# One product of the block's token weights, spread over the four row groups by VectorE

**Profile.** One profiled execution on the slowest core, in us unless ns is written; L12 is line 12 of the kernel. 1 busy time (PEld: TensorE's weight loads), 2 busy tenths in 40 slices (PEclk: granted clock), 3 DMA queues, 4 the chain that ended last, 5 costly groups with the idle time before them and its releaser, 6 DMA issues.

```text
span 862.7 us, 25553 instructions
## 1 busy us (share of the span) xinstructions
PE 747.8 (87%) x11303; PEld 584.9 (68%) x11303; DVE 334.5 (39%) x919; ACT 199.6 (23%) x404; POOL 2.6 (0%) x22
## 2 busy tenths in 40 slices
PE   3899998998887897768998999999787999888665
PEld 3487786687665776647676888668575788666544
DVE  0468697551631121111224599821531222112012
ACT  2232213402411221102122633140341122121100
POOL 1000000000000000000000000000000000000000
PEclk9899998899799999989998999998899999999898
DMA  9999999045899999999999460096679993999995
GB/s 352 378 390 391 387 381 392 5 157 217 312 410 421 415 426 415 425 417 420 422 373 366 156 216 1 5 404 276 227 316 414 426 386 147 424 418 421 415 425 233
DMA packets 70671, 284.25 MB, mean 329 GB/s; under 512 B 3520, under 2 KB 11840, under 8 KB 62016
## 3 DMA queue, kind: packets, MB, share of 16 engines
q1 hardware_dynamic: 70592, 283.05, 83.2%
HBM read 281.99 MB, written 1.05 MB: 328 GB/s over the span
## 4 chain that ended last, share of the span: by engine, by line
PE 76%; DMA 13%; issue 5%; SPq 3%; DVE 2%; ACT 1%; DVEq 0%
PE ps L992 17%; PE ps L1009 9%; PE ps L792 7%; PE ps L882 6%; PE ps L973 6%; DMA ring<-w_down 4%; PE ps L645 4%; PE ps L573 4%; DMA ring<-w_up 4%; DMA lent_mixer<-w_gate 3%; PE ps L1002 3%; DMA ring<-w_dqkv 3%; PE ps L862 3%; SPq L468 2%; PE ps L937 2%
## 5 line engine op out<-in xcount | busy, mean ns | idle before, releaser
L992 PE MATMUL ps<-ring,work 128*32 128x128 f32 x5440 | 175.3, 283 | 52.2 <-issue 27.6
L992 PEld LDWEIGHTS ps<-ring,work 128*32 128x32 f32 x5440 | 160.1, 114 | 67.7 <-issue 50.0
L1785 DVE TENSOR_TENSOR work<-ps,work 128x128 f32<-128x128 f32 x47 | 13.7, 291 | 220.3 <-PE ps L992 220.3
L1217 ACT ACTIVATE work<-ps 128x128 f32<-128x128 f32 x47 | 13.0, 277 | 360.9 <-PE ps L992 360.9
L973 PE MATMUL ps<-work 32*128 32x256 f32 x816 | 64.9, 424 | 8.9 <-issue 5.9
L1217 ACT ACT_TABLE_LOAD x47 | 60.3, 1283 | 0.9
L1525 DVE SCALAR_TENSOR_TENSOR work<-work,vecs 128x256 f32<-128x256 f32 x142 | 59.5, 478 | 0.8
L882 PE MATMUL ps<-hT,ring 128*128 128x256 f32 x256 | 56.1, 380 | 0.0
L973 PEld LDWEIGHTS ps<-work 32*128 32x128 f32 x816 | 40.2, 194 | 23.3 <-issue 19.3
L882 PEld LDWEIGHTS ps<-hT,ring 128*128 128x128 f32 x256 | 48.4, 190 | 8.5 <-issue 2.0
L1009 PE MATMUL ps<-ring,work 128*32 128x256 f32 x736 | 46.3, 386 | 3.5 <-DMA ring<-w_down 2.4
(11 more groups left out here) (290 smaller groups left out, 901.9 us busy)
## 6 DMA issues: line engine op xcount, KB each, us to landing
ring<-w_up SPq DMA_DIRECT2D x32, 2048.0 KB, 21.8
ring<-w_gate SPq DMA_DIRECT2D x27, 2048.0 KB, 20.2
ring<-ada_w SPq DMA_DIRECT2D x24, 2048.0 KB, 16.2
ring<-w_down SPq DMA_DIRECT2D x17, 2048.0 KB, 22.6
lent_tokens<-w_down SPq DMA_DIRECT2D x10, 2048.0 KB, 22.2
lent_mixer<-w_down SPq DMA_DIRECT2D x5, 2048.0 KB, 18.0
lent_mixer<-w_gate SPq DMA_DIRECT2D x5, 2048.0 KB, 16.9
ring<-pw SPq DMA_DIRECT2D x8, 1024.0 KB, 13.5
```

The source lines that it names most:

```text
L992: ins = mm(PS[BLK * q:BLK * q + BLK, i, 0:P], hgb[:, k, :], w[:, k, q * P:(q + 1) * P], start=(k == 0), stop=(k == KD - 1))
L1217: A(sg, PS[:, 0, 0:P], ACT.Silu).then_inc(silu_done[l], 1)
```

**Timings so far.**

| | before |
|---|---|
| time, median of 3 runs | 861.4 us |
| the profiled execution's own time | 864.5 us |
| its span | 862.7 us |
| PE busy | 747.8 us (87%) |
| DVE busy | 334.5 us (39%) |
| granted TensorE clock, mean | 0.938 |
| L1002 PE, x752 | 32.7 us busy, 288 ns each |
| L1789 DVE, x47 | 22.7 us busy, 484 ns each |
| L1777 DVE in 300 to 400 us, x10 | 2.9 us busy, 3.6 us idle before ("issue") |
| share of the chain that ended last, L992, L1009, L973, L1002 | 17%, 9%, 6%, 3% |
| L1009 groups in that chain, 397 to 463 us | 9 |
| L1009 groups in that chain, 640 to 733 us | 12 |

**Computes.**

```python
def moe_ffn(h, gates, w_gate, w_up, w_down):
    out = jnp.zeros_like(h)
    for e in range(N_EXPERTS):          # 16; h is 256 x 1024
        a = jax.nn.silu(h @ w_gate[e]) * (h @ w_up[e])      # 1024 -> 512
        out = out + gates[..., e:e + 1].astype(h.dtype) * (a @ w_down[e])
    return out
...
for i in range(DEPTH):                  # 2
    ...
    gates = route(h, router_w, router_bias)
    x = x + gate2 * moe_ffn(h, gates, moe_w_gate[i], moe_w_up[i], moe_w_down[i])
```

**Patch.** TensorE makes the matrix of the weights once, in partitions 0 to 31 of PSUM bank 0. VectorE writes it, masked, four times, to the four groups of 32 partitions of `wpb`. The copy of the next block's rows is moved ahead of the wait for that product, and the copy of the next block's weights ahead of the four writes.

```diff
@@ TensorE, one_block @@
                     for t in range(NT):
-                        for q in range(4):
-                            ins = mm(PS[BLK * q:BLK * q + BLK, 0, t * P:(t + 1) * P], wtb[:, t, :], ident,
-                                     start=True, stop=True)
+                        ins = mm(PS[0:BLK, 0, t * P:(t + 1) * P], wtb[:, t, :], ident, start=True, stop=True)
                     ins.then_inc(wp_done[l], 1)
@@ VectorE, one_block @@
                     v.tensor_copy(aT, PS[:, 2, 0:P]).then_inc(at_ready[l], 1)
-                    dve.wait_ge(wp_done[l], nth(j))
-                    v.tensor_scalar(wpb, PS[:, 0, 0:T], mask[:, bass.ds(j[0], 1)], None,
-                                    ALU.mult).then_inc(wpb_ready[l], 1)
                     s = first_slot(after(j))
                     rows_of(s)
+                    dve.wait_ge(wp_done[l], nth(j))
                     weights_of(s)
+                    for q in range(4):
+                        ins = v.tensor_scalar(wpb[BLK * q:BLK * q + BLK, :], PS[0:BLK, 0, 0:T],
+                                              mask[0:BLK, bass.ds(j[0], 1)], None, ALU.mult)
+                    ins.then_inc(wpb_ready[l], 1)
                     dve.wait_ge(dn_done[l], nth(j))
```

**Outcome.** Change in run time: +1.7%.

The changed kernel took 876.3 us (median of 4 runs, 873.13 to 881.47) and the kernel before 862.4 us beside it (860.07 to 863.46). The ratio is 1.0166, with a 95% interval of 1.0126 to 1.0207: it is slower. The profiled execution took 874.8 us, its span is 873.0 us.

What follows compares the result with a forecast made beforehand. The prediction took the expert blocks to be held in turn by TensorE and the weights' transfers. 19 x 0.9 = 17 us, plus 0.5 us per layer's end, less about 2 us, gave +16 us: 877.5 us, range 868 to 891.

Steps and rivals of the forecast that it cites:

- Nothing saved on TensorE, per block: Weights' product in the expert blocks: four passes into one group take about as long as sixteen, saving 0 to 0.1 us.
- Its way to the other side: Expert blocks: fewer TensorE instructions shorten its instruction stalls, transfers absorb nearly all the wait, ending near 856 us; faster 0.04.
- The rows taken earlier: VectorE's copy of the next block's rows, moved ahead: gains nothing, since the rows were no late wait.
- 0.9 us for each block that pays: Between expert blocks: the gate product waits for the last of four writes, about 349.4 instead of 348.50 us.
- About 2 us taken off: Expert blocks: instruction stalls that overlap the new wait take about 2 us off the total loss.
- 19 paying blocks and 17 us: Eight gaps at 397 to 463 us and about 11 second-layer blocks pay 0.9 us each; transfers hide the others.
- The layer's end: End of each layer: the y copy stands behind the writes, adding 0.5 us each.

**Why the prediction was right, and which terms were mis-sized.**

The forecast was 877.5 us, within 868 to 891; the kernel took 876.3 us where the one before took 862.4.

**The main cause is the wait of TensorE for VectorE's four writes.** Each write takes 473 ns on 32 partitions, as one took 484 ns on 128, and the next block's gate product may not overwrite the bank that they read (a part of PSUM, the memory that TensorE writes its products to) before the last has read it. With the product put in the bank that is overwritten 1.8 us later, the wait moved there with it, and all work kept, the kernel took 861.1 us beside 861.6 for the kernel before; the whole loss was gone (the 95% interval of the ratio is 0.9964 to 1.0031). With two writes of 64 partitions instead of four of 32, the last of which ends shortly before the gate product could start, it took 862.0 us beside 861.2.

**Nothing saved on TensorE, per block: right.** Four passes in one row group took 0.62 us and sixteen in four groups 0.65, and the forecast allowed 0 to 0.1 us. Its way to the other side, that fewer instructions shorten TensorE's stops (idle time in the expert blocks in which it waits for nothing that the profile shows) and the time falls to 856 us, did not come: with four passes and the wait out of the way the stops sum to 40.0 us, with sixteen to 40.6, and the time stayed as before.

**The rows taken earlier gain nothing: right.** With the copies of the next rows and weights moved ahead, and nothing else changed, the kernel took 862.6 us beside 861.6.

**0.9 us for each block that pays, in which the gate product waits for the last write: a little small.** It was 1.05 us. The last write ended 3.07 us after VectorE began to copy the turned activation (343.30 to 346.37), where the forecast had 3.02, and the gate product began 0.15 us behind that end, where 0.05 had been allowed. Inside the 3.07 us two small misses cancelled: the time ahead of the rows copy was 0.54 us and not 0.35, and the small weights copy, put at 0.15 us, ran almost wholly beside the rows copy. In blocks without another stop the pitch went from 7.24 to 8.29 us.

**About 2 us taken off because the new wait overlaps TensorE's stops for instructions: this term missed.** Single stops are up to 3.6 us long. The changed kernel and the one with the product in another bank have the same stream of TensorE instructions. In one block both stop with 103 of the gate and up products' 128 passes done, the one with the wait for 0.81 us and the other for 1.86: the wait had used up 1.05 us of it. In total these stops were 40.0 us without the wait and 27.5 us with it, 12.5 us less. The forecast had seen the effect and sized it at a sixth of that.

**19 paying blocks and 17 us: the place was only partly right, and the total in part luck.** The forecast let the last eight gaps of the first layer's 24 blocks and eleven gaps of the second layer's 23 pay, and no others. The fair comparison is the kernel with the product in another bank, whose stream is the same. Beside it the eight gaps took 67.8 us and not 60.3, 7.5 us for a forecast of 7.2; the second layer's first eleven gaps 97.1 and not 90.9, 6.2 us for 9.9; its last eleven 122.4 and not 120.0, 2.4 us for nothing. The first fifteen gaps, under a full transfer queue, lost nothing (150.5 and 151.7), as forecast. Together, with the 1.1 us that the first fifteen gained, that is 14.9 us. Beside the kernel before, whose stream has sixteen passes and stops at other places, the same four stretches lost 2.5, 5.0, 1.2 and -0.3 us, and 4.2 us were lost between the layers, while 3.0 us were gained ahead of the first block. Beside that kernel the time is not lost only where the wait stands.

TensorE waited for the write in 35 blocks and not in 19, 28.0 us together, since blocks that later stand waiting for a transfer also wait for the write first. Waits for transfers gave back 4.9 us (26.4 us without the wait, 21.5 with it). The sum is 28.0 plus 35 x 0.2 us of lost overlap, less 12.5, less 4.9: 17.6 us, against the 14.9 us of the gaps, so 2.7 us of it is not accounted for. The two spans (873.0 and 859.4) differ by 13.6 us, as 1.3 us came back outside the gaps. So the total came out right because a wait counted too short and in too few blocks stood against an overlap counted too small.

With the change in the first layer alone the kernel took 9.3 us more than before and with it in the second alone 9.4; the forecast's terms were 7.7 and 10.4 before the overlap. But of the first, 7.5 us lie between the layers and 2.2 in the first layer's blocks (6.2 beside the stream with the product in another bank, where the blocks took 211.9 us and not 218.2). So that agreement is in part luck.

**The layer's end: right.** The y copy stands behind the writes there, and the last combination waits for it. From the start of the last block's turn of the activation to the end of the span it took 10.21 us before and 10.89 after, and in the first layer from that start to the last combination 3.37 and 4.04: 0.7 us each for a forecast of 0.5.

**Open:** why the kernel with sixteen passes put back beside the four writes took 883.5 us, 7 us over the changed kernel, when without the wait their number made no difference to the time. Blocks that nothing else stops are equally long; the stops for instructions are 37.2 us and not 27.5. A stream of another length stops at other passes, and how much of a stop lies behind a wait then changes. That is an argument, and no run moved the stops alone. The number of passes does not give the stops by itself: without a wait for the write they sum to 40.6 us with sixteen passes, 23.1 with eight and 40.0 with four, in equal times, as waits for transfers were 30.1, 43.3 and 26.4 us. Open too is the granted clock between the layers, which differs from kernel to kernel in code that none of them changed.

**What to carry to other kernels.**

On VectorE a copy to fewer partitions of the same columns took as long (473 ns on 32, 474 on 64, 484 on 128), so a copy split in four costs four copies; whether that matters is decided by who waits for the last one. Before adding work between a PSUM read and the signal that frees its bank, look at which matmul overwrites the bank next, and give the product a bank that is wanted later. A wait put ahead of a stop that would have come anyway is partly free, so a cost per block times the number of blocks is an upper bound: here 1.05 us in 47 blocks would be 49 us, and the kernel lost 14. To read from traces what a wait costs in each stretch, compare kernels with the same stream of instructions; beside one with another stream the stops lie elsewhere, and a stretch can seem to lose a third of what it lost.

**What the runs showed of the hardware that was not expected.**

The stops for issue sit at fixed places of TensorE's instruction stream, not at fixed times: with 103 of 128 passes done in the same block of the changed kernel and the one with the product in another bank, which have equal streams, and in the kernel before and the one with the copies moved, which also have equal streams, with 6 of 128 left in another block (451.51 and 449.47 us):

```profile
451.51 0.42 PE L992 MATMUL ps<-ring,work 128*32 128x128 f32 x6 [0.89 <-issue]
```

```profile
449.47 0.42 PE L992 MATMUL ps<-ring,work 128*32 128x128 f32 x6 [1.28 <-issue]
```

The queue that loads instructions moved 1.10 MB in 67 packets in the kernel before, and 1.05 MB in 64 in the changed one, 16 KB each. The Trainium skill, page "Runtime: NRT & Kernel Launch", section "Instruction fetch mechanics", has the stream refilled in blocks of 16 KiB and calls the cost of crossing one "mostly hidden". The packets' size agrees; fixed places fit such a boundary, though no row ties a stop to a packet. If they are its boundaries, the cost is not hidden here, where the transfers run at over 400 GB/s for much of the time: 40.6 us of stops in the kernel before.

At the start of the second layer's norm, 32 matmuls of one column took 6.99 us in the changed kernel instead of 4.80, under a granted clock of 0.50 (466 to 474 us), which is the level of 1.2 GHz; before it was 0.72 (466 to 472 us), between the two levels. With the product in another bank they took 6.55 us at 0.54. TensorE had been idle for 1.3 us ahead of the first layer's last combination in both of these kernels and 0.63 us in the kernel before, and 1.6 us ahead of the 32 matmuls in all three. That idle time alone does not decide it: with the change in the second layer only it was 0.63 us, as before, and the 32 matmuls took 6.04 us at 0.58, while with the copies moved, 0.63 us too, they took 4.63 us at 0.75. The 2 us belong to no block, and what sets the clock there stays open.
